# Moving modulation units of a recurrent encoder from the last scan stages to the stage ahead of the first scan

### Which function is being tuned?

```python
D_MODEL, SEQ, DEPTH, RW_HEAD = 1024, 256, 2, 64
def _trunk(x, c, P):
    sc = jax.nn.silu(c)
    for l in range(DEPTH):
        mod = sc @ P['ada_w'][l] + P['ada_b'][l]            # (1, D) @ (D, 6 D), float32
        sh_m, sc_m, g_m, sh_f, sc_f, g_f = split(mod, 6)
        h = _rmsnorm(x, ng[0]) * (1 + sc_m) + sh_m
        out = _rwkv_mixer(h, ...) if l == 0 else _gqa_mixer(h, ...)
        x = x + g_m * _rmsnorm(out, ng[1])
        h = _rmsnorm(x, ng[2]) * (1 + sc_f) + sh_f
        x = x + g_f * _rmsnorm(_conv_ffn(h, ...), ng[3])

def _wkv_scan(r, w, k, v, a, b, reverse):                   # in _rwkv_mixer, once in each direction
    def step(S, inp):
        sa = einsum('bhij,bhj->bhi', S, a_t)
        S = S * w_t + sa * b_t + v_t * k_t
        return S, einsum('bhij,bhj->bhi', S, r_t)
```

### What does the change do?

Stage -1 gets ten units, two at each solver level; stages 0 and 1 keep five; stages 2 to 6 get four, so that nothing is left at their last level. The stages that turn gathered rows into columns move from 1, 3, 4, 6 to 0, 2, 3, 5.

```diff
-        batch_stage = {1: 1, 3: 2, 4: 3, 6: 4}
+        batch_stage = {0: 1, 2: 2, 3: 3, 5: 4}
...
-        stage_units = lambda i: range(BATCH + 5 * (i + 1), BATCH + 5 * (i + 2)) if i < KT - 1 else range(0)
+        UNITS_OF = (10, 5, 5, 4, 4, 4, 4, 4, 0)
+        stage_units = lambda i: range(BATCH + sum(UNITS_OF[:i + 1]), BATCH + sum(UNITS_OF[:i + 2]))
+        at_level = lambda i, l: stage_units(i)[2 * l:2 * l + 2] if i < 0 else stage_units(i)[l:l + 1]
...
             def late_unit(i, l):
-                units = stage_units(i)
-                if l < len(units):
-                    u, r = units[l], i + 2
+                for u in at_level(i, l):
+                    r = i + 2
                     if l == 0:
                         pe.wait_ge(bon_in, 2 * r)
...
             def unit_taken(i, l):
-                if l < len(stage_units(i)):
-                    pe.wait_ge(row_out, stage_units(i)[l] + 1)
+                for u in at_level(i, l):
+                    pe.wait_ge(row_out, u + 1)
...
-                    pe.wait_ge(var_root, i)
+                    if i:
+                        pe.wait_ge(var_root, i)
...
             def late_out(i, l):
-                units = stage_units(i)
-                if l < len(units):
-                    unit_out(units[l], 7, UNIT)
+                for u in at_level(i, l):
+                    unit_out(u, 7, UNIT)
```

More of the change, by code:

```diff
@@ L523, in encoder_trunk @@
         LOW = dict(scan=0, mlp0=KT, keys=KT + 4, queries=KT + 8, out=KT + 9, mlp1=KT + 11)
-        stage_units = lambda i: range(BATCH + 5 * (i + 1), BATCH + 5 * (i + 2)) if i < KT - 1 else range(0)
+        UNITS_OF = (10, 5, 5, 4, 4, 4, 4, 4, 0)
+        stage_units = lambda i: range(BATCH + sum(UNITS_OF[:i + 1]), BATCH + sum(UNITS_OF[:i + 2]))
+        at_level = lambda i, l: stage_units(i)[2 * l:2 * l + 2] if i < 0 else stage_units(i)[l:l + 1]
+        assert BATCH + sum(UNITS_OF) == UNITS
         @block.sync
```

### What does the profiler show before the change?

The page is one execution under the profiler, slowest core; times in us unless marked ns, Lnnn a source line. Parts: engine busy times, 40 slices in busy tenths (PEclk is TensorE's granted clock), DMA queues, the critical chain, the costliest instruction groups (busy, mean ns, idle before and its releaser), DMA issues.

```text
span 842.9 us, 20216 instructions; the slowest of 8 cores (830.4 to 842.9 us)
## 1 busy us (share of the span) xinstructions
PE 748.3 (89%) x8584; PEld 577.5 (69%) x8584; DVE 518.3 (61%) x1015; ACT 435.1 (52%) x811; POOL 116.2 (14%) x175
## 2 busy tenths in 40 slices
PE   3999997577878898888998999999999988999996
PEld 1699986355555565565677999999888655845553
DVE  0297855544754765664447777776544764668895
ACT  1465524344545555444337555554445745577774
POOL 0000002423514425320100000000001232000000
PEclk9999999988998889899899999999999999999998
DMA  9998423545546446354241555566654562389970
GB/s 275 339 329 275 155 76 113 182 140 210 182 139 216 166 156 218 120 189 157 82 147 55 196 179 190 181 182 193 198 190 164 175 225 91 135 272 319 341 265 14
DMA packets 37818, 156.60 MB, mean 186 GB/s; under 512 B 4448, under 2 KB 6304, under 8 KB 31200
## 3 DMA queue, kind: packets, MB, share of 16 engines
q1 hardware_dynamic: 37728, 155.31, 55.3%
HBM read 154.87 MB, written 0.26 MB: 184 GB/s over the span
## 4 chain that ended last, share of the span: by engine, by line
PE 69%; DVE 10%; ACT 8%; DMA 7%; issue 4%; SPq 1%; POOL 1%; POOLq 0%; ACTq 0%; DVEq 0%
PE ps L1108 7%; PE ps L1221 5%; PE ps L1149 5%; PE ps L1301 5%; PE ps L1151 5%; PE ps L1150 5%; PE ps L627 5%; DMA pt<-in_params 3%; DMA late_unit<-in_ada_w 3%; PE ps L964 3%; PE ps L684 3%; PE ps L686 3%; PE ps L685 3%; PE ps L780 2%; PE ps L1292 2%
## 5 line engine op out<-in xcount | busy, mean ns | idle before, releaser
L1721 DVE TENSOR_TENSOR split_w<-raw_w,split_w 128x1024 fp32r<-128x1024 f32 x138 | 169.5, 1239 | 56.6 <-ACT split_w L1321 56.1
L1321 ACT ACTIVATE split_w<-raw_w 128x1024 fp32r<-128x1024 f32 x141 | 147.1, 1052 | 38.5 <-PE ps L1108 30.8
L1149 PE MATMUL ps<-h_hi,split_w 128*128 128x256 f32 x352 | 99.9, 284 | 1.4 <-DVE h_lo L2098 1.3
L1151 PE MATMUL ps<-h_hi,split_w 128*128 128x256 f32 x352 | 99.6, 283 | 0.0
L1150 PE MATMUL ps<-h_lo,split_w 128*128 128x256 f32 x352 | 99.6, 283 | 0.0
L1149 PEld LDWEIGHTS ps<-h_hi,split_w 128*128 128x128 f32 x352 | 67.6, 192 | 2.0 <-DVE h_lo L2098 1.0
L1150 PEld LDWEIGHTS ps<-h_lo,split_w 128*128 128x128 f32 x352 | 67.6, 192 | 0.0
L1151 PEld LDWEIGHTS ps<-h_hi,split_w 128*128 128x128 f32 x352 | 67.6, 192 | 0.0
L627 PE MATMUL ps<-late_unit,csil 128*32 128x256 f32 x640 | 52.6, 440 | 14.8 <-DVE k_all L1848 4.5
L684 PE MATMUL ps<-x_split,split_w 128*128 128x256 f32 x192 | 55.2, 288 | 1.7 <-DVE x_split L1761 1.7
L686 PE MATMUL ps<-x_split,split_w 128*128 128x256 f32 x192 | 53.5, 279 | 0.0
(11 more groups left out here) (313 smaller groups left out, 1557.2 us busy)
## 6 DMA issues: line engine op xcount, KB each, us to landing
late_unit<-in_ada_w SPq DMA_DIRECT2D x40, 1024.0 KB, 5.6
raw_w<-in_up SPq DMA_DIRECT2D x68, 512.0 KB, 4.7
raw_w<-in_down SPq DMA_DIRECT2D x36, 512.0 KB, 4.6
raw_w<-in_proj_w SPq DMA_DIRECT2D x24, 512.0 KB, 11.4
first_unit<-in_ada_w SPq DMA_DIRECT2D x8, 1024.0 KB, 18.7
more_w<-in_up SPq DMA_DIRECT2D x9, 512.0 KB, 7.0
raw_w<-in_rw_o SPq DMA_DIRECT2D x8, 512.0 KB, 3.3
raw_w<-in_at_q SPq DMA_DIRECT2D x7, 512.0 KB, 4.3
```

Of the source, the lines that this page charges most:

```text
L1149: mm(bank(up_bank(t, x)), wh[:, o:o + P], h_hi[:, k], start=(k == 0), stop=False)
L1151: last = mm(bank(up_bank(t, x)), wl[:, o:o + P], h_hi[:, k], start=False, stop=(k == KT - 1))
L1321: A(split_w[:, piece_part[n], 0], raw_slots[raw_slot[n]], ACT.Copy).then_inc(w_hi, 1)
L1721: V.tensor_tensor(split_w[:, piece_part[n], 1], raw_slots[raw_slot[n]], split_w[:, piece_part[n], 0].bitcast(F32), ALU.subtract).then_inc( ...
```

### What were the times without the change?

| | before |
|---|---|
| time, median of 3 runs | 848.6 us (844.5 to 852.9) |
| the profiled execution's own time | 844.7 us |
| its span, slowest core | 842.9 us (cores 830.4 to 842.9) |
| TensorE busy | 748.3 us, 89% |
| VectorE busy | 518.3 us, 61% |
| ScalarE busy | 435.1 us, 52% |
| products of late units (line 627) | 640, the first at 151.0 us, the last at 389.5 us |
| loads of late units | 40 of 1024 KB, 5.6 us to landing (median) |
| chain that ended last, late-unit loads | 3% of the span |

### Faster or slower?

New time over old: 1.0196, so slower.

The kernel became slower: 865.2 us (median of 5 runs) where the kernel before took 850.5 us beside it, a ratio of 1.0196 with a 95% interval of 1.0133 to 1.0259, or about 17 us (11 to 22). The profiled execution took 862.7 us with a span of 860.9 us (cores 854.7 to 860.9), against 844.7 and 842.9 before.

A forecast was written before the change was run, and what follows sets the result against it. The prediction put the path through the stage ahead of the first scan, paced by loads through two buffers and the gather. 14 us added less 12 us given back made +2 us: 851 us, between 839 and 862.

The forecast's parts named there:

- 14 us added ahead of the first scan: Stage -1 with ten units: the last solver level starts near 186 us, not 172.4, about 14 us, all on the path.
- the pair of loads: Late units of stage -1 through two buffers: 7 to 9 us per pair, a 6.3 us load, two products and evictions.
- The gather: Stage -1, between eighth and ninth late unit: gathering eight rows takes 6.7 us from first issue to the eviction held back.
- The give-back: Later stages: 12 us returned, from the next stage's gather, units ahead of the last solver level, and gathers between stages.
- 6 for these units: Last five stages: one unit fewer ahead of the last solver level, 1.0 to 1.9 us each, together about 6 us.
- the windows it named for the pace of the stages: Scan stages, about 32 us each: pace alternates between TensorE's program order, the solver's VectorE steps and loads.
- was to give 4 us: The stage after the one ahead of the first scan: losing its gather returns some 4 us.
- The 2 us forecast for gathers between two stages: Later stages: gathers that now fall between two stages return perhaps 2 us.

### Why was the prediction wrong?

The prediction was 851 us, as a sum of 14 us added ahead of the first scan and 12 us given back later; the kernel took 865.2 us, outside its range of 839 to 862. It had the right path (the ten units lengthen the first stage, through two load buffers and the gather), and both sizes wrong to the same side. A unit is sixteen products of TensorE on 1 MB of loaded weights, with an eviction of the result by ScalarE; after eight units a gather of small DMAs collects the row that they filled.

- **The main cause: ten units ahead of the first scan lengthen that stage from 31.0 to 53.9 us (median of the cores), 22.9 us and not 14, and 15 us of it go with the wait for data.** Step by step: without the wait of the ninth unit's eviction for the gather the stage took 50.2 us (3.7 us for the gather); without the loads of eight units as well, 38.6 us (11.7 us for the loads, with the lower clock that goes with waiting for them). The 7.5 us that remain above the five units of before are put down to the turns of products and evictions of five more units, in the program order of TensorE and ScalarE; as the stage before had 6.3 us of waiting for a load in its own chain, they are a net figure.
- **The term that was mis-sized is the pair of loads.** The prediction put 7 to 9 us on a pair and had the first eight units done at 177 us. They were done at 183.5: after the first pair, the next three took 9.4 us each, (183.5 - 155.3) / 3. The waits for loads, 8.1, 6.4 and 5.1 us, were on average near the 6.3 us that the prediction took; what it left out are the two things around them. The granted clock of the stage fell from 0.84 to 0.68, and seven of the ten units ran at the lower level of 1.2 GHz, 1.94 us each and not 1.07; in the run that left out the loads of units three to ten, these eight took 1.07 us each on its slowest core. The Trainium skill, TensorE: Matmul & The Clock Gate, "Part 1: The HAM clock gate", describes the throttled clock as the default that activity releases; the trace agrees in that five of the seven slow units stand behind a wait of TensorE of 1.7 us or more. And the load of a pair's columns, next in SyncE's queue, held one unit's load back by 2.2 us.
- **It is the late start of the loads, more than their bytes.** With four buffers and a second row buffer, and all of the 10 MB still loaded, the stage took 41.2 us, only 2.6 us more than with eight of the ten loads left out, and the kernel was level with the one before (ratio 1.0029, 0.9965 to 1.0093). So having only two load buffers and one row makes 12.7 of the stage's 22.9 us, and with more of both the loss of 17 us is gone from the total, although the stage stays 10 us longer than before.
- **The gather was rightly placed and rightly sized** (7.2 us from issue to eviction, 6.7 predicted), but it does not add in full: once it is gone, the last unit waits for its load, and 3.7 us come back. Nor is its length its own: with the loads of eight units left out, the same gather landed after 1.8 us and not 5.0.
- **The give-back was the other failed step: 12 us forecast, 2.7 us seen.** The stages that scan the first six pairs (0 to 5) went together from 187.6 to 184.9 us (median of the cores), which is inside their scatter of 182.8 to 187.6 over all kernels run. Four units instead of five in the last five stages, with the first stage and the gathers as before, gave a ratio of 1.0012 (0.9952 to 1.0072): at most 4 us, where the prediction had 6 for these units. It had said that VectorE ends as late in some stages, and still counted them; the windows it named for the pace of the stages give busy times, not what a stage waits for. The chain after shows stage 3, which scans the fourth pair, ending through the preparation of the next pair: GpSimd's products until 313.9 us, ScalarE's exponentials and a table load until 316.5, and only then TensorE. Stage 0, which lost its gather, was to give 4 us and had the same length (32.0 and 31.8 us, medians of the cores): it took over the work of turning a batch into columns, and its chain still goes through four of its own five units, at 1.0 to 1.9 us each.
- **The slowest core pays less than the median core.** By the start of stage 6 the median core is 22 us later (362.0 to 384.4), the slowest 16 us (369.7 to 386.0): the cores stood 12 us apart before and 3 us apart after. The total, that of the slowest core, rose by 17 us. Why they stood closer is not shown; that the long stage draws them together does not hold in general, as with the second row buffer, a stage of 50.2 us, they stood 14 us apart at this point.

What stays open is whether the relief of the later stages is worth nothing or 4 us; no run here separates these. The 2 us forecast for gathers between two stages were not measured by themselves, as no run moved the batches alone. Nor was it tried whether four buffers and a second row would also speed the kernel before.

### What carries over to other kernels?

A stage in which an engine is idle is not a free place for work that brings its own data: count the loads that can be on the way before the stage begins, and price the rest by the whole cycle of free buffer, issue, landing, product, at the clock that TensorE has after a wait. Work taken from a stage comes back only as far as the next chain behind it, so look for that chain in the stage that ends latest before counting the gain. When two waits stand one behind the other, removing either shows little (four load buffers 5.0 us, a second row buffer 3.7 us), and both together more than the sum (12.7 us).

### What did the hardware show that was not expected?

- A small transfer on the queue that also carries large loads lands the later, the more of them are on the way. The gather's four 8 KB pieces landed after 1.8 to 1.9 us (median, on each of the eight cores) with the loads of eight units left out, after 2.7 to 5.2 us with two load buffers and after 9.0 to 10.5 us with four; on the core where it took 10.4 us, the 1 MB loads took 8.9. The Trainium skill, DMA: Bandwidth & Descriptors, "Queues, rings and completion order", says that on each DMA engine the descriptors from one issuing engine are consumed in ring order; the trace agrees, as the gather is issued from SyncE behind the loads. No run issued it from another engine, so the order in the queue is not separated here from the sharing of the DMA engines.
- Leaving out eight 1 MB loads made that stage alike on all cores, 38.2 to 38.6 us, where it had been 46.9 to 53.3 us with them (second row buffer in both, one traced execution each). Loads alone do not spread the cores, though: with four load buffers and all loads they took 48.0 to 49.1 us.
